# Rope's sine products swapped by DMA, weight sums on VectorE, and turned tiles in new places

**Trace summary.** One profiled execution on the slowest core, in us unless ns is written; L12 is line 12 of the kernel. 1 busy time (PEld: TensorE's weight loads), 2 busy tenths in 40 slices (PEclk: granted clock), 3 DMA queues, 4 the chain that ended last, 5 costly groups with the idle time before them and its releaser, 6 DMA issues. The chain is left out here.

```text
span 1191.9 us, 18500 instructions
## 1 busy us (share of the span) xinstructions
PE 1127.2 (95%) x7012; PEld 1004.3 (84%) x7012; DVE 818.2 (69%) x1333; ACT 507.3 (43%) x950; POOL 169.9 (14%) x118
## 2 busy tenths in 40 slices
PE   6999997999999999999999999798999999999996
PEld 5899996888896666699999999788899757769996
DVE  5886576667888876662487755857787887666135
ACT  4734332434366543451364333333334845445122
POOL 2004222111100000002120322312110000000211
PEclk9999998999999999999999999899999999999998
DMA  9632231112064442382142132211104361106003
GB/s 345 239 95 76 76 100 32 52 36 59 9 229 159 142 150 81 112 287 80 41 150 56 47 118 82 76 52 36 49 20 134 133 219 54 45 16 249 1 27 133
DMA packets 71210, 122.02 MB, mean 102 GB/s; under 512 B 4561, under 2 KB 59985, under 8 KB 68049
## 3 DMA queue, kind: packets, MB, share of 16 engines
q1 hardware_dynamic: 71120, 120.83, 30.4%
HBM read 98.62 MB, written 16.42 MB: 97 GB/s over the span
## 5 line engine op out<-in xcount | busy, mean ns | idle before, releaser
L1217 PE MATMUL psum<-h_hi,unit_hi 128*128 128x384 f32 x576 | 202.6, 352 | 1.6 <-issue 1.6
L1217 PE MATMUL psum<-h_hi,unit_lo 128*128 128x384 f32 x576 | 197.4, 343 | 0.0
L1217 PE MATMUL psum<-h_lo,unit_hi 128*128 128x384 f32 x576 | 194.8, 343 | 0.0
L1081 PE MATMUL psum<-h_hi,w_hi 128*128 128x384 f32 x528 | 179.0, 339 | 2.7 <-DVE x L2397 1.7
L1081 PE MATMUL psum<-h_hi,w_lo 128*128 128x384 f32 x528 | 176.7, 335 | 0.0
L1081 PE MATMUL psum<-h_lo,w_hi 128*128 128x384 f32 x528 | 176.7, 335 | 0.0
L1217 PEld LDWEIGHTS psum<-h_hi,unit_hi 128*128 128x128 f32 x576 | 112.2, 195 | 4.9 <-issue 4.6
L1217 PEld LDWEIGHTS psum<-h_hi,unit_lo 128*128 128x128 f32 x576 | 112.1, 195 | 0.0
L1217 PEld LDWEIGHTS psum<-h_lo,unit_hi 128*128 128x128 f32 x576 | 111.5, 194 | 0.0
L922 POOL TENSOR_TENSOR unit_sum<-raw 128x512 f32<-128x512 f32 x36 | 52.5, 1457 | 392.8 <-PE psum L1217 316.1
L1081 PEld LDWEIGHTS psum<-h_hi,w_hi 128*128 128x128 f32 x528 | 99.1, 188 | 6.2 <-issue 4.2
(11 more groups left out here) (296 smaller groups left out, 2268.7 us busy)
## 6 DMA issues: line engine op xcount, KB each, us to landing
raw<-in_w_in SPq DMA_DIRECT2D x18, 1024.0 KB, 5.6
raw<-in_w_mod SPq DMA_DIRECT2D x15, 1024.0 KB, 5.2
first_mod<-in_w_mod_first SPq DMA_DIRECT2D x8, 1024.0 KB, 15.3
raw<-in_w_out SPq DMA_DIRECT2D x10, 768.0 KB, 5.7
tab<-in_c_rope SPq DMA_DIRECT2D x6, 1152.0 KB, 7.6
x<-in_xT SPq DMA_DIRECT2D x3, 1536.0 KB, 9.5
gate_scratch<-mg SPq DMA_DIRECT2D x4, 1152.0 KB, 4.4
mix<-gate_scratch SPq DMA_DIRECT2D x2, 2304.0 KB, 10.4
```

The source lines that it names most:

```text
L1081: mm = pe.matmul(psum[:, bank, 0:BLK], w_[:, k, :], h[:, k, blk(n)], start=(k == 0 and i == 0), stop=(k == KD - 1 and i == 2))
L1217: mm = pe.matmul(psum[:, bank, 0:BLK], w_[:, k, :], h[:, k, :], start=(start and k == 0 and i == 0), stop=(stop and k == 3 and i == 2))
```

**Timings so far.**

- time, median of 3 runs: 1198.74 us (1198.49 to 1198.75)
- the profiled execution's own time: 1193.73 us
- its span: 1191.9 us
- granted TensorE clock, mean: 0.98
- busy: TensorE matmuls, VectorE, ScalarE, GpSimd: 1127.2, 818.2, 507.3, 169.9 us
- products by units (L1217), first to last start: 86.0 to 919.0 us, in two stretches (one a layer)

**Task.**

```python
z = h @ w_in                                  # (1152, 1024) @ (1024, 2752)
(cv_h, cv_b, cv_c, cv_g, m_q, m_kv, m_kr, m_g, s_q, s_k, s_v, s_g) = jnp.split(z, _split_points(), axis=-1)
cq  = rmsnorm(m_q, q_norm_g)                  # query latents, 256 wide
ckv = rmsnorm(m_kv, kv_norm_g)                # key and value latents, 128 wide
krope = rope(m_kr, pos, MLA_THETA)
q = rope(s_q.reshape(B, T, SWA_HEADS, SWA_HD), pos, SWA_THETA)
k = rope(s_k.reshape(B, T, SWA_KV_HEADS, SWA_HD), pos, SWA_THETA)
o_swa = sink_attention(q_blocks, k_band, v_band, swa_sink, valid)   # local, in chunks of 64

def rope(x, pos, theta):
    ...
    return jnp.concatenate([x1 * cos - x2 * sin, x1 * sin + x2 * cos], axis=-1)
```

**Patch.** Rope: a chunk is taken from PSUM as two products, with the cosine (into its place) and with the sine (into mix row 7, free at that time); DMA moves the sine product's quarters to their partners' rows, and one subtraction is left. Before, the chunk was copied, the copy's quarters were moved, and two products and an addition followed. The rope keys of the latent attention stay as they were. The four sums of a pair move from GpSimd to VectorE. Turns of latents, values and tiles, and the VectorE and ScalarE work around them, get new places.

```diff
 # SyncE, swap_halves
                     for a, b in QUADS:
-                        sp.dma_start(rot[a:a + 32, :], rope_rows(c)[b:b + 32, :]).then_inc(halves_in.sem, 16)
+                        src = mix[b:b + 32, 7, :] if ROPED.index(c) else krT[b:b + 32, :]
+                        sp.dma_start(rot[a:a + 32, :], src).then_inc(halves_in.sem, 16)
 # GpSimd: weight_sum(p, u) and its calls go; VectorE has it, with the same waits
-                    lane.link(pool.tensor_tensor(as_unit(p, unit_sum[u % RING_SLOTS]), a, b, ALU.subtract), w_sum)
+                    tt(as_unit(p, unit_sum[u % RING_SLOTS]), a, b, ALU.subtract, sig=w_sum)
 # TensorE
                 def sample_query_spread():
                     pe.wait_ge(lat_rstd.sem, lat_rstd.at(lane.layer, 2))
-                    pe.wait_ge(lat_c.sem, lat_c.at(lane.layer, 2))
+                    pe.wait_ge(svt_c.sem, svt_c.at(lane.layer, 3))
 ...
                         pe.wait_ge(z_dve.sem, z_dve.at(lane.layer, 2 * SK_SV + 2))   # turn_values(0)
-                        pe.wait_ge(q_ok.sem, q_ok.at(lane.layer, 1))
+                        pe.wait_ge(lat_c.sem, lat_c.at(lane.layer, 2))
 ...
-                    elif after == "P3":
+                    elif after == "B12":                                            # with_latents
                         turn_latents(0)
                         turn_latents(1)
-                    elif after == "B12":
-                        turn_latents(2)
-                        sample_query_spread()
 ...
                         pe.wait_ge(lat_c.sem, lat_c.at(lane.layer, 3))               # local_scores(0)
-                        pe.wait_ge(svt_c.sem, svt_c.at(lane.layer, 3))
+                        pe.wait_ge(q_ok.sem, q_ok.at(lane.layer, 1))
 ...
                     def then(after):                                                # with_local(t)
-                        if t == 0 and after in ("B11", "block 2", "B21"):
-                            turn_values(("B11", "block 2", "B21").index(after))
+                        if t == 0 and after == "T3":
+                            turn_latents(2)
+                        elif t == 0 and after in ("P1", "B11", "block 2"):
+                            turn_values(("P1", "B11", "block 2").index(after))
+                        elif t == 0 and after == "B21":
+                            sample_query_spread()
                         elif t == 0 and after == "T2":
                             local_scores(0)
-                        elif after == ("T4" if t else "B22"):
+                        elif after == ("B22" if t == 0 else "T1" if t == ST else "T4"):
                             local_turn(t)
-                        elif t and after == ("P1" if t > 2 else "B11"):
+                        elif t and after == ("B11" if t > 2 else "block 2"):
                             local_turn(t - 1)
-                        elif t and after == "block 2":
+                        elif t and after == ("block 2" if t > 2 else "B21"):
                             local_weigh(t - 1)
                             local_scores(t)
-                        elif after == "P3":
+                        elif after == "P3" and t < ST:
                             local_weigh(t)
-                            if t < ST:
-                                local_scores(t + 1)
-                            else:
-                                turned(0)
-                        elif after == "B12" and t == ST:
-                            turned(1)
-                            turned(2)
+                            local_scores(t + 1)
+                        elif t == ST and after == "T4":
+                            local_weigh(ST)
+                        elif t == ST and after in ("B22", "P3", "B12"):
+                            turned(("B22", "P3", "B12").index(after))
 # VectorE, take(c) of S_Q and of the first chunk of SK_SV, and work(c)
-                        cp(b3(rope_rows(c)), z, sig=z_dve)
+                        dve.wait_ge(tab_in.sem, tab_in.at(lane.layer, 16))
+                        dve.wait_ge(lat_acc.sem, lat_acc.at(lane.layer, 1))
+                        dve.wait_ge(halves_in.sem, halves_in.at(lane.layer, 64 * n))
+                        tt(b3(rope_rows(c)), z, b3(tab[:, 0, :]), ALU.mult)
+                        tt(b3(mix[:, 7, :]), z, b3(tab[:, 1, :]), ALU.mult, sig=z_dve)
 ...
                         dve.wait_ge(halves_in.sem, halves_in.at(lane.layer, 64 * (n + 1)))
-                        tt(out, out, tab[:, 0, :], ALU.mult)
-                        tt(rot[:], rot[:], tab[:, 1, :], ALU.mult)
-                        tt(out, out, rot[:], ALU.add, sig=roped)
+                        if n == 0:
+                            dve.wait_ge(tab_in.sem, tab_in.at(lane.layer, 0))
+                            tt(out, out, tab[:, 0, :], ALU.mult)
+                            tt(rot[:], rot[:], tab[:, 1, :], ALU.mult)
+                        tt(out, out, rot[:], ALU.subtract if n else ALU.add, sig=roped)
 # VectorE, unit_rest
-                    if w == T1:
-                        dve.wait_ge(w_sum.sem, w_sum.at(lane.layer, 4 * (p - WHOLE) + 3))
-                    elif w == T2:
-                        dve.wait_ge(w_sum.sem, w_sum.at(lane.layer, 4 * (p - WHOLE) + 4))
 # VectorE, the loop over the pairs
                     t = 2 * (p - S_G)
-                    if t >= 2:
-                        local_normalise(t - 1)
                     if p == CV_B + 1:
                         conv_tap(1, 2)
+                    if p == S_Q + 1:
+                        work(2 * S_Q)
                     if p > WHOLE:
                         take(2 * p - 1)
-                        if p == SK_SV + 1:
-                            work(2 * SK_SV)
-                            query_norm()
                         if p == S_G + 1:
                             local_gate(0)
+                    weight_sum(p, T1)
+                    weight_sum(p, T2)
                     share_7(p)
+                    weight_sum(p, T4)
                     if p == CV_C + 1:
                         conv_tap(0, 1)
+                    if p == SK_SV + 1:
+                        work(2 * SK_SV)
                     unit_rest(p, T2)
-                    if p == S_Q + 1:
-                        work(2 * S_Q)
                     unit_rest(p, T1)
                     unit_rest(p, T4)
+                    if p == S_Q + 1:
+                        work(2 * S_Q + 1)
+                    if p == SK_SV + 1:
+                        query_norm()
                     if t >= 2:
                         local_gate(t - 1)
                         local_maxima(t)
                     whole_0(p)
 ...
-                    if t >= 2:
+                    if t > 2:
                         local_normalise(t)
                     share_6(p)
                     unit_rest(p, B22)
+                    if t == 2:
+                        local_normalise(t)
 ...
                     share_5(p)
+                    weight_sum(p + 1, T3)
                     if t == 0:
                         local_normalise(0)
                     unit_rest(p, B12)
 ...
                     whole_1(p)
-                    if p == S_Q + 1:
-                        work(2 * S_Q + 1)
                     if t == ST:
+                        local_gate(t)
                         query_parts()
+                    if p != SK_SV:
+                        unit_rest(p + 1, T3)
                     take(2 * p)
-                    unit_rest(p + 1, T3)
                     if p == SK_SV:
+                        unit_rest(p + 1, T3)
                         latent_norm()
                         query_mean()
                     whole_3(p)
-                    if t >= 2:
+                    if 2 <= t < ST:
                         local_gate(t)
                     if 0 <= t < ST:
                         local_maxima(t + 1)
                     unit_rest(p + 1, B11)
+                    if 0 <= t < ST:
+                        local_normalise(t + 1)
+                    unit_rest(p + 1, B21)
                     if p == CV_B:
                         conv_tap(1, 1)
-                    unit_rest(p + 1, B21)
```

More of the change, by code:

```diff
@@ L225 @@
 Y_ENDS = 8
-DVE_STEPS, ACT_STEPS = 259, 48
+DVE_STEPS, ACT_STEPS = 256, 48
 class Signal:
@@ L927, in latent_root @@
                     pool.tensor_tensor(rstdl[:, i, :], meanl[:, i, :], mhalf[:], ALU.pow).then_inc(lat_rstd.sem, 1)
-                weight_sum(WHOLE, T3)
                 for p in range(WHOLE, len(PAIRS)):
-                    weight_sum(p, T1)
-                    weight_sum(p, T2)
-                    weight_sum(p, T4)
                     if p == WHOLE:
@@ L936, in layer @@
                         pool.tensor_tensor(mix[:, 1, :], mix[:, 1, :], mix[:, 7, :], ALU.add).then_inc(lat_acc.sem, 1)
-                    if p + 1 < len(PAIRS):
-                        weight_sum(p + 1, T3)
                     if p == SK_SV:
```

(58 more changed lines are left out.)

**Estimate beforehand.** TensorE was taken to bound the products by areas, losing time in waits for VectorE. Gone: 13 us for latents and values, 11 for turns, about 4 from the clock; new waits take 6: 22 us less, 1177 us, between 1160 and 1198.

**Effect.** The edit saved 3.1% of the run time.

The kernel takes 1160.76 us (median of 4 runs, 1157.99 to 1164.79) against 1198.62 us before (4 runs, 1198.42 to 1198.75): a ratio of 0.9687, 95% interval 0.9657 to 0.9717. The profiled executions took 1159.58 and 1193.73 us, their spans are 1157.8 and 1191.9 us.

What follows compares the result with a forecast made beforehand.

Steps and rivals of the forecast that it cites:

- The latents and values: Waits of TensorE before the turned latents and values, 16.5 us over both layers: 13 us counted as gone.
- The turns of the probabilities: Waits of TensorE before the turns of the local probabilities, 17 us over both layers: 11 us counted as gone.
- The clock: TensorE's clock, below 1 where it waited: about 4 us expected to come back.
- New waits for sums behind other VectorE work: New TensorE waits for weight sums standing behind other VectorE work, some expected in the late local tiles: 6 us lost.
- the forecast's way to a slower kernel: VectorE too full, TensorE waiting about 2 us in each of twelve pairs: +24 and -17 us, 1206 us; slower: chance 0.14.
- VectorE pays for it: VectorE takes over 36 weight sums a layer at 0.76 us each: some 27 us a layer, 3 us a pair.
- The rope: On VectorE, three swapped ropes each lose one pass over 1152 columns, about 1.7 us: 5 us a layer.

**Why the prediction was right, and which step of it was not.**

The main cause. In the stretch with the products by units TensorE waited for VectorE before the small transposes that are placed between products: 33.5 us over two layers (10.6 for the latents, 5.9 for the values, 17.0 for the probabilities of the local attention), of 64.7 us idle in all. Of these 3.4 us were left after the change. After four of the six such waits in a layer TensorE also ran at half its clock (1.2 in place of 2.4 GHz) for some us; after the change that is left in one place a layer, behind a new wait. So its busy time fell too, by 9.7 us, for the same matmuls. Idle and busy time together fell by 34.1 us, which is the whole difference of the two profiled spans. The time fell by 38 us, from 1198.62 to 1160.76 us; the other 4 us are not in the profiles, as the profiled execution before, at 1193.73 us, was 4.9 us under its median, and the one after 1.2 us.

The forecast was 1177 us, between 1160 and 1198. The direction was right, the size too small: 22 us against 38. That the median lies inside the range, by 0.76 us, is luck: two of the four executions took less than 1160 us.

- The latents and values: 13 of 16.5 us were counted as gone. 13.1 us went. This term was right.
- The turns of the probabilities: 11 of 17 us were counted as gone. All 17.0 went, so this term was 6 us short.
- The clock: 4 us were counted. TensorE's busy time fell by 9.7 us. In proportion this is the term that was mis-sized most. One wait of 5.3 us before the latents' turn was followed by about 3 us at half clock and cost some 7.6 us in all; the granted clock of 0.88 in the 30 us around it said so, and only a part of it was taken into the sum. Waits of 2.0 and 2.9 us were followed by half clock too, though not all.
- New waits for sums behind other VectorE work: 6 us were counted. 8.0 us of new waits came, 5.8 of them for sums, at one place; the other 2.2, before products, are for low parts. In the last full tile ScalarE waits 5.61 us for a weight sum that stands behind 3.4 us of convolution taps and a 1.36 us product on VectorE; its copy of the turned probabilities follows that split, and TensorE waits 2.88 us a layer for the copy. This was the forecast's way to a slower kernel, at a quarter of the 24 us that it had there.

With the measured terms the sum is 13.1 + 17.0 + 9.7 - 8.0 = 31.8 us; 2.3 us of small waits elsewhere make up the 34.1.

The step that failed is "VectorE pays for it": the sums were taken as a load of 27 us a layer, weighed against the rope's saving, and expected to cost time. With the sums alone moved to VectorE, and nothing else, the kernel took 1170.69 us against 1195.8 us, a ratio of 0.9800 (0.9785 to 0.9815). The sums do take 24.9 us a layer of VectorE's time: 0.692 us each, where 0.76 was taken from passes that GpSimd's work had lengthened. But VectorE's busy time over both layers rose by 23.0 us only, for 49.8 us of sums. In the first layer's stretch the low parts of the units, which took 27.9 and 26.7 us for 35 each, take 24.2 each; nine additions of 128x4 fell from 5.3 to 1.5 us; the wait of 11.0 us for GpSimd's sums is gone. Those alone are 21 us, of busy time and waiting together; new are 3.5 us in which VectorE's sums wait for TensorE. Which of them frees the turns, the shorter passes or the wait, or that a sum takes 0.69 us on VectorE and 1.29 us on GpSimd, no run has told apart.

The rope was undersized as well. It was taken as 5 us a layer, given back to the sums. With the new rope alone the kernel took 1172.17 us against 1193.55 us. It takes three passes of 1.36 us or more a layer out of VectorE's work, and one rope's work moves forward with it, so that just ahead of the latents' scaling two passes stand where four stood; which of the two does more is open. The latents' wait fell from 10.6 to 2.9 us, the values' from 5.9 to nothing; TensorE's busy time fell by 10.6 us with them, a part of it because waits that stayed as long were less often followed by half clock.

The three parts (the new places of the turns and the work around them, the sums on VectorE, the new rope) draw on one budget and don't add up. Alone they bring 2.35% (places), 2.0% (sums) and 1.7% (rope); together 3.1%. Of the 17.0 us before the probabilities the sums alone leave about 3 and the places alone 5.5; of the 10.6 us before the latents the places leave 6.4 and the rope 2.9; the 5.9 us before the values go with any of the three, but for 1.3 with the sums. With places and rope, and the sums left on GpSimd, the kernel took 1155.48 us against 1195.8 us, a ratio of 0.9668 (0.9653 to 0.9682); the whole change has 0.9687 (0.9657 to 0.9717). So the sums' move, which alone is worth 2%, brings nothing that can be measured here once the other two are made. It trades waits: with the sums on GpSimd 5.5 us before the turns of the probabilities and 4.2 before products stay and none before the latents; with them on VectorE it is 5.8 us before the weighing, 3.4 before the latents and 2.2 before products. Whether it costs something is open: the intervals overlap, and the two were timed on different chips.

**What to carry to other kernels.**

When one engine waits for another at a few fixed points, count the lateness there as a budget: work taken away in front of the point, a later point, and a faster neighbour engine all draw on the same microseconds, so their gains alone must not be added, and the first one or two take nearly all. Add to a long wait of TensorE what it may run at half clock behind it; here four of six waits a layer, of 2.0 to 5.3 us, had that cost. And before work is moved off GpSimd, look at what VectorE's passes take beside GpSimd and away from it: the move may cost less than the work itself.

**What the runs showed of the hardware that was not expected.**

VectorE and GpSimd held each other up. A subtraction of 128x512 with both operands in SBUF took at least 0.691 us; in the kernel before the longest took 3.16 us, in the one after all 144 lay between 0.691 and 0.695 us. In the first pair by units, the first of three low parts began 0.06 us after GpSimd's addition of 2.67 us and the three took 2.5 us more than alone. An earlier pass of VectorE that began 0.09 us ahead of GpSimd's sums took its usual 1.76 us, and GpSimd's two sums took 4.20 us and not 2.6. So in these two collisions the later one lost. VectorE's additions with one operand in PSUM, 128x384, took 0.553 to 0.557 us in the kernel before and 0.554 us in the mean with the sums moved.

The Trainium skill, page "GPSIMD Engine Reference", section Specifications, lists the SBUF interfaces as shared with VectorE, with contention for VectorE instructions that have two SBUF inputs. The trace agrees: 3.16 us at the longest against 0.69 us for passes with two SBUF inputs, and no change for those with one.
